# The last group of the sample's column sums moves into the last gate and up chunk of a hybrid decoder step on eight cores

**Profiler page.** The page is one execution under the profiler, slowest core; times in us unless marked ns, Lnnn a source line. Parts: engine busy times, 40 slices in busy tenths (PEclk is TensorE's granted clock), DMA queues, the critical chain, the costliest instruction groups (busy, mean ns, idle before and its releaser), DMA issues.

```text
span 401.4 us, 5454 instructions; the slowest of 8 cores (398.6 to 401.4 us)
## 1 busy us (share of the span) xinstructions
PE 367.2 (91%) x2182; PEld 220.7 (55%) x2182; DVE 205.0 (51%) x454; ACT 80.0 (20%) x188; POOL 26.5 (7%) x44
## 2 busy tenths in 40 slices
PE   5489999999999999998999994899999999999990
PEld 5267756879846445556666442464444444466570
DVE  1111203998513145427344105219999998069965
ACT  1021245322221133212322003131011011120000
POOL 1000002005000004712000002000000000000000
PEclk9599999999999699999999999799999999999987
DMA  7999999279999999879983004792999999939001
GB/s 191 258 323 335 315 345 334 87 205 319 317 323 330 333 338 304 263 207 287 302 252 122 0 2 93 189 294 100 273 312 335 330 333 299 273 126 288 2 0 53
DMA packets 11437, 94.21 MB, mean 235 GB/s; under 512 B 2195, under 2 KB 2836, under 8 KB 6292
## 3 DMA queue, kind: packets, MB, share of 16 engines
q1 hardware_dynamic: 8640, 80.59, 63.2%
q0 software_dynamic: 1472, 11.54, 10.2%
q10 hardware_dynamic: 1300, 1.75, 1.6%
HBM read 93.18 MB, written 0.69 MB: 234 GB/s over the span
## 4 chain that ended last, share of the span: by engine, by line
PE 72%; DVE 16%; DMA 5%; ACT 3%; issue 2%; SPq 1%; DVEq 0%
PE ps L1108 19%; PE ps L675 7%; DVE arena_x L1221 7%; PE ps L659 5%; DMA ring<-in_w_early 5%; PE ps L956 4%; PE ps L842 4%; PE ps L858 4%; PE ps L1002 4%; PE ps L753 3%; PE ps L1125 3%; PE ps L843 2%; DVE arena_y L1221 2%; PE ps L969 2%; PE ps L1025 2%
## 5 line engine op out<-in xcount | busy, mean ns | idle before, releaser
L1108 PE MATMUL ps<-ring,arena_x 128*128 128x512 f32 x176 | 77.7, 595 | 0.2 <-ACT arena_x L610 0.2
L1221 DVE SCALAR_TENSOR_TENSOR arena_y<-ring,u_s,arena_y 128x512 f32<-128x512 f32 x77 | 57.9, 752 | 2.7
L1108 PEld LDWEIGHTS ps<-ring,arena_x 128*128 128x128 f32 x176 | 32.6, 190 | 38.9 <-issue 38.4
L675 PE MATMUL ps<-arena_y,arena_x 128*128 128x288 f32 x128 | 36.8, 432 | 5.6 <-ACT arena_x L475 5.6
L1125 PE MATMUL ps<-ring,arena_y 128*128 128x256 f32 (+1 forms) x132 | 40.8, 467 | 0.0
L1125 PEld LDWEIGHTS ps<-ring,arena_y 128*128 128x128 f32 x132 | 25.6, 198 | 13.6 <-issue 11.4
L675 PEld LDWEIGHTS ps<-arena_y,arena_x 128*128 128x128 f32 x128 | 23.8, 199 | 14.7 <-issue 8.6
L659 PE MATMUL ps<-ring,cT 128*32 128x512 f32 (+1 forms) x288 | 26.5, 489 | 2.9 <-DMA ring<-in_w_early 2.7
L1183 DVE TENSOR_REDUCE mod_tmp<-ps 128x8 f32<-128x32 f32 (+1 forms) x18 | 3.2, 180 | 49.2 <-PE ps L671 49.1
L1221 DVE SCALAR_TENSOR_TENSOR arena_x<-ring,h_s,arena_x 128x1024 f32<-128x1024 f32 x21 | 27.0, 1285 | 1.1
L753 PE MATMUL ps<-u_own,ring 128*128 128x145 f32 x192 | 24.7, 287 | 0.0
(11 more groups left out here) (318 smaller groups left out, 432.5 us busy)
## 6 DMA issues: line engine op xcount, KB each, us to landing
ring<-in_w_gu SPq DMA_DIRECT2D x11, 2048.0 KB, 12.5
ring<-in_w_ada SPq DMA_DIRECT2D x10, 2048.0 KB, 27.0
ring<-in_w_dn SPq DMA_DIRECT2D x5, 2048.0 KB, 10.8
ring<-in_w_conv SPq DMA_DIRECT2D x3, 2048.0 KB, 18.7
arena_x<-in_x_cols SPq DMA_DIRECT2D x8, 512.0 KB, 18.4
ring<-in_w_early SPq DMA_DIRECT2D x8, 512.0 KB, 19.4
ring<-in_w_wo SPq DMA_DIRECT2D x2, 2048.0 KB, 14.5
ring<-in_w_cq SPq DMA_DIRECT2D x1, 1536.0 KB, 30.0
```

What stands on the lines that cost most here:

```text
L675: return pe.matmul(ps[:, KV_BANK[t], 0:NKV], uT[:, k, t * P:(t + 1) * P], w_kv[:, k], start=k == 0, stop=k == KD - 1)
L1108: last = pe.matmul(ps[:, WO_BANKS[n % 2], :], u2T[:, k], w_gu[n][:, k], start=k == 0, stop=k == KD - 1)
L1221: last = ts(acc, w, s, None, ALU.mult) if first and j == 0 else stt(acc, w, s, acc, ALU.mult, ALU.add)
```

**Timings so far.**

| | before |
|---|---|
| time, median of 3 runs (lowest to highest) | 404.91 us (404.52 to 405.26) |
| the profiled execution: its time / its span on the slowest core | 403.24 / 401.4 us |
| spans of the eight cores | 398.6 to 401.4 us |
| TensorE (PE) busy | 367.2 us, 91% |
| VectorE (DVE) busy | 205.0 us, 51% |
| ScalarE (ACT) busy | 80.0 us, 20% |
| mean granted TensorE clock of the slowest core | 0.960 |
| chain that ended last | PE 72%, DVE 16%, DMA 5%, ACT 3% |

**Computes.**

```python
def run_layer(x, c, pos, conv_prefix, attend, lw):
    mod = (jax.nn.silu(c) @ lw['w_ada'] + lw['b_ada'])[:, None, :]
    sh_a, sc_a, g_a, sh_f, sc_f, g_f = jnp.split(mod, 6, axis=-1)
    ...
    x = layer_norm(ALPHA * x + (1 + g_a) * a, lw['ln1_g'], lw['ln1_b'])
    u = x * (1 + sc_f) + sh_f
    f = (jax.nn.silu(u @ lw['w_gate']) * (u @ lw['w_up'])) @ lw['w_down']
    x = layer_norm(ALPHA * x + (1 + g_f) * f, lw['ln2_g'], lw['ln2_b'])
    return x, lat, kr, conv_state
```

**Patch.** The third group's sums (`sample_rows(2)`) and turns (`turn_rows(2)`) leave the down product, where they stood behind its second and third step, and go between the products of the last gate and up chunk: the sums behind the fourth product, the turns behind the seventh. ScalarE's two operations for this group go ahead of the silu of the last chunk, from behind the last copy of turned hidden columns. VectorE multiplies the sample's second and third group ahead of the prompt's last hidden chunk, no longer behind it. No operation is added or removed.

```diff
@@ ScalarE
                     if n - 1 in COLUMNS_AFTER:
                         silu_columns(COLUMNS_AFTER[n - 1])
+                    if n == NGU - 1:
+                        copy_rows(2)
+                        silu_columns(2)
                     act.wait_ge(gu_sum, n + 1)
...
                 copy_hT(NGU - 2)
                 copy_hT(NGU - 1)
-                copy_rows(2)
-                silu_columns(2)
                 norm_s(1)
                 root_of_variance(1)
@@ TensorE
                         if n == 0 and k == 5:
                             sample_variance(0, 6)
+                        if n == NGU - 1 and k == 3:
+                            sample_rows(2)
+                        if n == NGU - 1 and k == 6:
+                            turn_rows(2)
                     last.then_inc(gu_sum, 1)
...
                     if j % 4 == 3:
                         last.then_inc(dn_sum, 1)
-                    if j == 1:
-                        sample_rows(2)
-                    if j == 2:
-                        turn_rows(2)
                 pe.wait_ge(hT_out, NGU)
@@ VectorE
                         hidden_s(0)
-                hidden(NGU - 1)
                 hidden_s(1)
                 hidden_s(2)
+                hidden(NGU - 1)
                 dve.wait_ge(hs_ok, 3)
```

**Predicted.** The prediction took TensorE to bound the tail: 404.91 us less the 0.91 us wait gives 404.0, and 0.2 us counted for the clock gives 403.8 us, in a range from 402.2 to 404.6.

**Effect.** New time over old: 0.9949, so faster.

| | before | after |
|---|---|---|
| time, median | 405.55 us | 402.69 us |
| ratio after / before | | 0.9949 (95% interval 0.9934 to 0.9964) |
| profiled execution: its time / span of its slowest core | 403.24 / 401.4 us | 403.20 / 401.4 us |
| first gate and up product to VectorE's last operation, eight cores, profiled execution | 131.09 to 132.49 us | 129.90 to 129.92 us |
| cores whose TensorE clock falls behind the one-column products, profiled execution | 3 of 8 | 0 of 8 |

The account below looks back on a forecast made before the run.

Parts of the forecast that it names:

- The start of VectorE's passes: Sample's down passes on VectorE start right behind the last hidden chunk, near 348.0 in place of 354.27, some 6.3 us earlier.
- the last hidden chunk: Last hidden chunk, taken by VectorE at 346.22 us before the change, comes about 1.34 us later, as does the first down product.
- The moved sums and turns wait for nothing: In the last gate and up chunk, sums need VectorE's result at 340.1 us and stand near 342.2, so nothing waits.
- TensorE's sum stays: 0.99 us of column sums and 0.35 us of turns move from down projection to last chunk; TensorE's total is unchanged.
- The wait: TensorE's 0.91 us wait at 383.15 for VectorE's down passes goes; it is all the sample's lateness costs the end.
- TensorE then bounds the tail: At the kernel's end, only 0.91 us of VectorE's earlier start counts, since TensorE sets the end: 404.91 - 0.91 = 404.0 us.
- The clock: TensorE's clock falls behind the wait and one-column products, losing 1.7 us; without the idle time 0.2 us was counted as regained.
- The slower end: Behind the one-column products, the fall comes sooner, covers 5.4 us at half clock: 2.0 us more, 406.0 us; slower had chance 0.04.
- no fall at all: Without the idle 0.91 us, the clock's fall behind the one-column products may be missing, giving down to 402.3 us.

**Why the prediction was right in its direction and half in its size.**

The main cause of the gain is that the sample's down passes on VectorE end before TensorE needs them. Before, TensorE waited 0.91 us for them ahead of the one-column sums, and behind that wait its clock fell on some cores. With VectorE delayed again by 6.19 us of idle work, and all of the moved work left at its new place, the gain was gone: ratio 0.9994 (0.9959 to 1.0030), the wait at 0.96 us, the stretch from the first gate and up product to VectorE's last operation at 131.15 us or more, where the changed kernel has 129.9.

**The start of VectorE's passes** was forecast some 6.3 us earlier, and is 6.15 us earlier; the last hidden chunk, which it follows, came 1.55 us later where 1.34 were forecast (8.87 us behind the start of the last gate and up chunk, before 7.32). The moved sums and turns wait for nothing, as was said: VectorE ends its column sums at 342.30 and TensorE starts on them at 344.44. That TensorE's sum stays held too: its products ahead of the one-column ones end 117.72 us after the first gate and up product before, after, and with VectorE delayed again.

**The wait** was priced at its idle time, 0.91 us, as all that the sample's lateness costs the end. It cost 1.18 us on the cores without a fall: the stretch went from 131.09 to 129.91 us. The other 0.27 us are what the one-column products lose when they wait for VectorE and do not follow straight on other products: without the wait they start 0.16 us before the record of the products ahead of them ends, and last 1.84 us, not 1.95. The kernel before with one down pass left out shows both numbers with nothing moved.

**"TensorE then bounds the tail"** is the step that failed. At full clock the chain leaves TensorE where the one-column products end, and VectorE's layer norm work of 10.5 us sets the end (384.26 + 1.84 to 396.61 us in the profile after). TensorE has slack there. Only on the cores whose clock falls does the chain go through ten more of its records first (3.59 us on one of them). So the end moved by when those products end, not by a sum of TensorE's work.

**The clock** was the term mis-sized most. The fall was said to lose 1.7 us and 0.2 us of it was counted. Measured, a fall lengthens a core's stretch by 1.2 to 1.4 us (132.28 to 132.49 against 131.09 us), less than 1.7 because part of TensorE's lost time lies beside VectorE's chain. But it happened on three of eight cores in the profile before, and on six of eight with VectorE delayed again, and the slowest core sets the time: 2.07 us of gain less 1.18 us leave about 0.9 us for it, an estimate. With TensorE busy through the wait and VectorE as late as before, no core fell, all eight had 131.08 to 131.09 us, and the ratio was 0.9965 (0.9933 to 0.9997). The split of the device time into 1.18 and 0.9 us is worked out from the traces; the interval of that ratio, 0.1 to 2.7 us, is too wide to prove it.

The Trainium skill, on its page "TensorE: Matmul & The Clock Gate" (section "What's actually happening"), says that "the default state is throttled, and activity releases the throttle." The traces agree: the granted clock was 1.00 up to the end of the one-column products on the core that the prediction read, then 0.69 over 3.20 us, and it stayed at 1.00 once idle time no longer stood ahead of them (none of 16 cores fell, where 9 of 16 did with it; the other seven kept 1.00 behind the same wait). By that sentence alone the fall would go with the wait, which is worth the 1.2 to 1.4 us of a falling core.

**The slower end** that was priced, a longer fall at 406.0 us, did not come: no core fell in the profile after.

**The sum.** 403.8 us was forecast, in a range from 402.2 to 404.6; the median was 402.69 us, and the gain 2.07 us (1.5 to 2.7) where 1.1 were forecast. The direction and the main cause held, VectorE's earlier end; the clock's term was short by about 0.7 us (0.2 against about 0.9) and the wait's by 0.27. The case that was named but counted only by 0.2 us, no fall at all, at 402.3 us, is the one that came. That figure is close partly by luck: it was made of 0.91 us for the wait, too little, and 1.7 us for the fall, too much.

**What to carry to other kernels.**

Price a short wait of TensorE by what follows it as well as by its length: the start that no longer overlaps, and the clock behind it, which may fall on only some cores and still count, since the slowest core sets the time. Ask the trace for the same lines on every core before a term is halved or dropped; here the eight cores of the profile before show the fall on three. And a gain that comes from one engine's lateness is tied to the other's speed: with TensorE at a lower clock, the changed kernel measured 1.0005 (0.9944 to 1.0066) of the kernel before, and VectorE had 10.6 us to spare in it.

**What was not expected of the hardware.**

In one profiled execution of each kernel, the clock fell behind 0.91 us of idle time followed by 1.95 us of one-column products on 3 of 8 cores, and behind 0.96 us on 6 of 8; the 1.84 us of one-column products without idle time ahead brought it down on none of 8. What sets which cores fall was not tried.
